# Three adjacent tensors of SBUF in another order: the split rows begin 128 bytes, not 64, beyond the ring's offset

## The chip, the cores and the metric

One Trainium2 chip, one core. The metric is the time on the device in microseconds for one execution of the whole program; less is better.

## What is computed

Three blocks run one after the other on one sequence of 256 tokens with 1024 features, all in float32.

```python
def reference(x, ...):
    x = first_block(x, ...)    # gated Fourier and convolution mixing, then experts
    x = second_block(x, ...)   # compressed, selected, windowed and block attention
    return third_block(x, ...) # two layers: four kinds of attention, then a gated FFN
```

The first block projects the normalised rows with a matrix of 1024 x 5632 (`w_in`), mixes them, adds the result to x and lets each of 16 experts work on 32 chosen tokens (three matrices of 8 MB each per expert). The second block projects with 1024 x 5912 columns and attends. Each layer of the third block projects with 1024 x 2720 columns, attends in four ways, and ends in a gated FFN of width 2816. Most of this is matrix products of 256 rows with weights that are used once.

## The kernel before

**Split products.** The dense products outside the experts are made of three TensorE products each. An operand is split into a high part, rounded to the type float32r, and a low part, the rest. `product` (L1503 to L1508) adds high by high, high by low and low by high into one PSUM bank. Two helpers call it: `cols3` (from L1545) takes 128 columns of weights as the stationary operand and moves 256 rows past them; `rows3` (from L1531) takes 128 rows as the stationary operand and moves 256 columns of weights past them. A piece of the projection is 48 TensorE products (2 halves x 8 slices of the contraction x 3), each with a weight load of its own. All of them go through `mm`, L1473.

```python
1505      (lh, ll), (rh, rl) = lhs, rhs
1506      mm(o, lh, rh, first, False)
1507      mm(o, lh, rl, False, False)
1508      return mm(o, ll, rh, False, last)
```

**The ring.** Weights land by DMA, issued by SyncE, in a ring of five slots of 16 KB per partition (six in the expert stage); the sixth holds two buffers for high parts. ScalarE casts a chunk of a slot into such a buffer (L695), VectorE subtracts it and leaves the low part in the slot itself (L704). Every slice of the ring that a product reads begins at a multiple of 512 bytes from the ring's start.

**The split rows, xR.** The rows that a block projects stand in xR, 16 KB per partition: eight slices of 256 tokens as high parts, then eight as low parts. ScalarE and VectorE write them. xR is the operand of the input projections of all three blocks, of the first block's output projection wo, the second block's wo2 and the third block's gate/up products (22 pieces a layer, gu0 to gu21, without a pause after the first). The same memory under the name x_moe takes one unit of the first expert's weights (L802).

**The other operands.** Rows for the remaining split products lie in the arena: fmR for wf (a piece has 24 products there) and convH and convL for wc in the first block, yR for wa and wb in the second, mixR for wo3 and actR for the down products in the third. actR begins 3 x 1024 + 48 words into the arena (L454).

**Order and waits.** The order of the work on each engine is written out by hand. In the first block TensorE goes through twenty pieces v0 to gb3 with products of another kind (the modulation vectors, small Fourier products) between most of them, then wf, wc and wo. In the second and third block, pieces are woven with attention jobs in parts of 6 or 12 products (`woven`, L180). In the third block gu0 starts, the transposes of the last rows come in after 18 of its products (`turn_raw`), then its other 30, then two products of ones with a diagonal, and then gu1 to gu21 in one stream of 1008 products, followed by the down products, 512 columns each.

**Allocation.** `sb` takes the next free columns of SBUF, `twice` takes them once and gives them two names (one for float32r). Each tensor's size is padded to whole 32 bytes per partition.

```python
299          ring, ring_r = twice("ring", RINGM * SLOT)
300          x = sb("x", TT * D).rearrange("p (t d) -> p t d", t=TT)
302          cst = sb("cst", a["c_kept"].shape[1])
303          vec1 = sb("vec1", 112)
304          vec2 = sb("vec2", 78)
305          stat = sb("stat", 512)
306          x_moe, xR = twice("xR", 2 * KT * T)
308          mt2 = sb("mt2", 2 * 512)
309          arena, arena_r = twice("arena", ARENA)
```

cst holds the constants (1162 columns of 4 bytes), vec1 and vec2 small vectors, one column of which is a scale or a bias, stat the statistics of norms and of softmax.

Of the kernel before, what the change touches and what calls it, by code (L numbers as in the profile page):

```python
# [280 lines left out]
def program(nc, a, cst_at, out):  # L281
    with ExitStack() as ctx:
        def sb(name, cols, parts=P):
            return ctx.enter_context(nc.sbuf_tensor(name, [parts, cols], F32))[:, :]
# [7 lines left out]
        def twice(name, cols):  # L292


            with nc.sbuf_tensor(name, [P, cols], F32) as t:
                t = t[:, :]
            return t, ctx.enter_context(nc.sbuf_tensor(name + "_r", [P, cols], F32R))[:, :]
# [2 lines left out]
        x = sb("x", TT * D).rearrange("p (t d) -> p t d", t=TT)  # L300

        cst = sb("cst", a["c_kept"].shape[1])
        vec1 = sb("vec1", 112)
        vec2 = sb("vec2", 78)
        stat = sb("stat", 512)
        x_moe, xR = twice("xR", 2 * KT * T)
        xR = xR.rearrange("p (c k t) -> p c k t", c=2, k=KT)
        mt2 = sb("mt2", 2 * 512)
        arena, arena_r = twice("arena", ARENA)
        psum = ctx.enter_context(nc.psum_tensor("psum", [P, 8, 512], F32))[:, :, :]  # L310
# [2435 lines left out]
```

## Time and profile before

| | us |
|---|---|
| median of 3 runs | 2134.13 (2130.15, 2134.13, 2134.3) |
| the profiled execution | 2127.52 |
| its span, first to last instruction | 2125.6 |
| TensorE busy | 1698.7 (80%), 13430 products |
| VectorE, ScalarE, GpSimd busy | 808.9, 646.7, 84.0 |
| DMA | 613.49 MB, 289 GB/s in the mean |

The stages in the span: the first block's dense part to about 260 us, the experts to about 1190 us, the second block to about 1445 us, the two layers of the third block to 1784 us and to the end. Matmuls are pipelined in the profile: the time given for one runs from its entry to a modelled end, and the next starts long before that end. The busy time of TensorE is the union of these.

### The profile page before, as it was taken

The numbers are of one execution on the slowest core, as the hardware profiler recorded it, in microseconds if no ns is written. First come the engines' busy times: TensorE is split into PE (matmuls) and PEld (weight loads), VectorE is DVE, ScalarE is ACT, GpSimd is POOL, SyncE is SP. The second block draws the span as 40 slices with busy tenths as digits, with TensorE's granted clock in tenths as the row PEclk, the third lists the DMA queues.
The fourth block names the chain that finished last, engine by engine and source line by source line (L and its number), as shares of the span: only waits on it lengthen the run. The fifth ranks groups of instructions, "written<-read, shape, count | busy, mean of one in ns | idle before, by whom it ended". The sixth has DMA issues, their size and how long they took to land.

```text
span 2125.6 us, 32653 instructions
## 1 busy us (share of the span) xinstructions
PE 1698.7 (80%) x13430; PEld 1230.6 (58%) x13430; DVE 808.9 (38%) x1592; ACT 646.7 (30%) x1144; POOL 84.0 (4%) x143
## 2 busy tenths in 40 slices
PE   5999975656665665666665799988999999999998
PEld 3889921211111221111111599988989988989996
DVE  2374621001101111100111457775656654666654
ACT  3334310000000000000000347654754434655433
POOL 2000010000000000000000200101100001000000
PEclk9999988877878778777778799999999999999999
DMA  9986789999999999999999853408065545146650
GB/s 367 334 317 230 287 366 428 429 429 427 429 429 429 429 429 429 427 429 428 429 429 429 321 199 120 140 18 285 21 197 165 195 170 179 53 139 189 198 179 20
DMA packets 152994, 613.49 MB, mean 289 GB/s; under 512 B 8816, under 2 KB 62138, under 8 KB 128312
## 3 DMA queue, kind: packets, MB, share of 16 engines
q1 hardware_dynamic: 148928, 604.47, 72.4%
q0 software_dynamic: 3200, 7.14, 1.2%
q8 instruction: 76, 1.25, 0.2%
q10 hardware_dynamic: 760, 0.39, 0.1%
q14 instruction: 30, 0.25, 0.0%
HBM read 610.88 MB, written 5.03 MB: 290 GB/s over the span
## 4 chain that ended last, share of the span: by engine, by line
PE 54%; DMA 38%; DVE 3%; ACT 1%; issue 1%; SPq 1%; DVEq 1%; POOL 0%; POOLq 0%; ACTq 0%
PE psum L1473 52%; DMA ring<-in_w_down_e 19%; DMA ring<-in_w_up_e 18%; DMA ring<-in_w_in 1%; PE psum L1843 1%; DVE ring_r L704 1%; SPq L750 0%; ACT arena L1070 0%; ACT ring_r L695 0%; PE psum L1578 0%; SPq L769 0%; DVE arena L2448 0%; POOL stat L945 0%; PE psum L2007 0%; PE psum L1992 0%
## 5 line engine op out<-in xcount | busy, mean ns | idle before, releaser
L1473 PE MATMUL psum<-ring,arena 128*32 128x512 f32 (+2 forms) x4314 | 537.6, 643 | 279.9 <-DMA ring<-in_w_up_e 128.1
L1473 PE MATMUL psum<-xR_r,ring_r 128*128 128x256 f32 x4416 | 542.9, 281 | 2.1 <-DVE xR_r L2087 1.3
L1473 PEld LDWEIGHTS psum<-xR_r,ring_r 128*128 128x128 f32 x4416 | 521.0, 188 | 12.7 <-issue 10.8
L1473 PEld LDWEIGHTS psum<-ring,arena 128*32 128x32 f32 x4314 | 155.3, 134 | 629.8 <-issue 211.9
L704 DVE TENSOR_TENSOR ring_r<-ring,ring_r 128x1024 fp32r<-128x1024 f32 (+2 forms) x332 | 377.9, 1172 | 192.0 <-ACT ring_r L695 191.3
L695 ACT CAST ring_r<-ring 128x1024 fp32r<-128x1024 f32 (+2 forms) x332 | 320.3, 1007 | 382.1 <-PE psum L1473 377.9
L1473 PE MATMUL psum<-arena 128*128 128x256 f32 (+7 forms) x1270 | 188.0, 374 | 21.2 <-DVE arena L2323 9.9
L2320 DVE TENSOR_TENSOR arena<-arena,psum 128x512 f32<-128x512 f32 x16 | 16.9, 1055 | 476.8 <-PE psum L1473 476.8
L1473 PE MATMUL psum<-ring_r,xR_r 128*128 128x256 f32 (+3 forms) x1344 | 170.8, 284 | 10.5 <-DVE xR_r L2072 6.9
L1473 PE MATMUL psum<-ring_r,arena_r 128*128 128x512 f32 (+1 forms) x912 | 168.2, 346 | 2.1 <-DVE mt L2699 2.1
L1473 PEld LDWEIGHTS psum<-ring_r,xR_r 128*128 128x128 f32 x1344 | 160.6, 191 | 13.2 <-DVE ring_r L704 7.2
L1473 PEld LDWEIGHTS psum<-ring_r,arena_r 128*128 128x128 f32 x912 | 145.6, 191 | 23.0 <-issue 2.5
L1473 PEld LDWEIGHTS psum<-arena 128*128 128x128 f32 (+4 forms) x1270 | 124.9, 178 | 54.8 <-issue 47.9
L2323 DVE TENSOR_TENSOR arena<-psum,arena 128x256 f32<-128x256 f32 x16 | 6.8, 425 | 289.4 <-PE psum L1473 289.4
L1228 ACT COPY arena<-psum 128x512 f32<-128x512 f32 x16 | 9.4, 586 | 324.3 <-PE psum L1762 324.3
L1224 ACT COPY arena<-psum 128x256 f32<-128x256 f32 x16 | 6.0, 372 | 282.6 <-PE psum L1473 282.6
L1226 ACT ACTIVATE arena<-psum 128x512 f32<-128x512 f32 x16 | 9.6, 597 | 226.9 <-PE psum L1473 226.9
L1290 ACT ACTIVATE arena<-arena,stat 128x256 f32<-128x256 f32 (+1 forms) x128 | 62.7, 490 | 41.6 <-DVE stat L2427 21.6
L1473 PE MATMUL psum<-arena_r,ring_r 128*128 128x256 f32 x480 | 57.6, 281 | 1.4 <-DVE ring_r L704 1.4
L1473 PEld LDWEIGHTS psum<-arena_r,ring_r 128*128 128x128 f32 x480 | 57.0, 188 | 1.8 <-DVE ring_r L704 1.8
L1301 ACT COPY arena<-psum 128x256 f32<-128x256 f32 (+1 forms) x112 | 38.9, 347 | 39.7 <-PE psum L1843 38.8
L2327 DVE TENSOR_TENSOR x<-psum,x 128x1024 f32<-128x1024 f32 x32 | 37.7, 1219 | 24.3 <-PE psum L1473 24.3
(270 smaller groups left out, 959.6 us busy)
## 6 DMA issues: line engine op xcount, KB each, us to landing
ring<-in_w_gate_e SPq DMA_DIRECT2D x64, 2048.0 KB, 25.9
ring<-in_w_down_e SPq DMA_DIRECT2D x63, 2048.0 KB, 26.4
ring<-in_w_up_e SPq DMA_DIRECT2D x62, 2048.0 KB, 24.9
ring<-in_w_in SPq DMA_DIRECT2D x30, 2048.0 KB, 12.5
ring<-in_w_ada SPq DMA_DIRECT2D x12, 2048.0 KB, 13.8
ring<-in_w_gate SPq DMA_DIRECT2D x22, 1024.0 KB, 5.5
ring<-in_w_up SPq DMA_DIRECT2D x22, 1024.0 KB, 8.2
ring<-in_w_down SPq DMA_DIRECT2D x10, 2048.0 KB, 7.8
```

The costliest lines, as they stand in the source:

```text
L695: nc.scalar.copy(high[:, k, :], w[:, k, :]).then_inc(c_high[blk], 1)
L704: nc.vector.tensor_tensor(low[:, k, :], w[:, k, :], high[:, k, :].bitcast(F32), ALU.subtract).then_inc(c_low[blk], 1)
L1224: nc.scalar.copy(xg, psum[:, 3, 0:T]).then_inc(e_xg, 1)
L1226: nc.scalar.activation(sil, psum[:, 0, :], ACT.Silu).then_inc(e_sil, 1)
L1228: nc.scalar.copy(hT.rearrange("p s n -> p (s n)"), psum[:, 3, :]).then_inc(e_hT, 1)
L1290: nc.scalar.activation(sbuf[:, b, 0:nk], sbuf[:, b, 0:nk], ACT.Exp, bias=jmin[:, b:b + 1], scale=-1.0, accum_out=jsum[:, b:b + 1]).then_in ...
L1301: nc.scalar.copy(d, psum[0:w[0], 6, 0:len(w) * P]).then_inc(probs, 1)
L1473: return nc.tensor.matmul(o, l, r, start=s, stop=e)
L1843: o = nc.tensor.transpose(psum[0:w, 6, c:c + P], sbuf[:, j % 4, at:at + w], ident)
L2320: v.tensor_tensor(gu.rearrange("p (s m) -> p s m", s=4), sil.rearrange("p (m s) -> p s m", s=4), psum[:, 1, :].rearrange("p (m s) -> p s m ...
L2323: v.tensor_tensor(ysb, psum[:, 2, 0:T], gate_y, ALU.mult).then_inc(e_y, 1)
L2327: v.tensor_tensor(x4_, psum[:, 4:8, t * T:t * T + T], x4_, ALU.add).then_inc(e_acc, 1)
```

## The change

The three tensors vec1, stat and xR change places: vec2 and xR follow the constants, vec1 and stat come behind xR. Nothing else is touched.

```diff
         cst = sb("cst", a["c_kept"].shape[1])
-        vec1 = sb("vec1", 112)
         vec2 = sb("vec2", 78)
-        stat = sb("stat", 512)
         x_moe, xR = twice("xR", 2 * KT * T)
         xR = xR.rearrange("p (c k t) -> p c k t", c=2, k=KT)
+        vec1 = sb("vec1", 112)
+        stat = sb("stat", 512)
         mt2 = sb("mt2", 2 * 512)
         arena, arena_r = twice("arena", ARENA)
```

## Rows read from the trace of the kernel before

**Rows 1.** The page's head and its first part: busy time of each engine.
```profile
span 2125.6 us, 32653 instructions
PE 1698.7 (80%) x13430; PEld 1230.6 (58%) x13430; DVE 808.9 (38%) x1592; ACT 646.7 (30%) x1144; POOL 84.0 (4%) x143
```

**Rows 2.** The page's fourth part: the chain that ended last, by engine.
```profile
PE 54%; DMA 38%; DVE 3%; ACT 1%; issue 1%; SPq 1%; DVEq 1%; POOL 0%; POOLq 0%; ACTq 0%
```

**Rows 3.** Groups by line and form: out<-moving,stationary, shapes, count, busy us, mean ns.
```profile
L1473 PE MATMUL psum<-xR_r,ring_r 128*128 128x256 f32 x4416 | 542.9, 281 | 2.1 <-DVE xR_r L2087 1.3 <-DVE ring_r L704 0.8
...
L1473 PE MATMUL psum<-ring_r,xR_r 128*128 128x256 f32 x1152 | 149.2, 285 | 10.5 <-DVE xR_r L2072 6.9 <-DVE xR_r L2066 2.2 <-DVE ring_r L704 1.1
```

**Rows 4.** TensorE's timeline inside seven streams: start us, length us, operands, count.
```profile
1609.82 110.44 PE L1473 MATMUL psum<-xR_r,ring_r 128*128 128x256 f32 x973
...
186.22 15.00 PE L1473 MATMUL psum<-xR_r,ring_r 128*128 128x256 f32 x126
...
202.83 9.89 PE L1473 MATMUL psum<-arena_r,ring_r 128*128 128x256 f32 x82
...
215.75 19.48 PE L1473 MATMUL psum<-arena_r,ring_r 128*128 128x256 f32 x164
...
1422.79 18.41 PE L1473 MATMUL psum<-ring_r,xR_r 128*128 128x256 f32 x161
...
1241.75 4.52 PE L1473 MATMUL psum<-ring_r,xR_r 128*128 128x256 f32 x37
...
1729.63 40.74 PE L1473 MATMUL psum<-ring_r,arena_r 128*128 128x512 f32 x179
```

**Rows 5.** Windows: length, busy of PE, PEld, DVE, ACT, POOL; PEclk, DMA share, GB/s.
```profile
1610.00:1720.00 110.00, 110.00 (x973) 110.00 (x973) 71.96 (x81) 45.58 (x51) 0.00 (x0) 1.00 0.58 192
185.00:201.00 16.00, 16.00 (x136) 15.84 (x135) 7.47 (x10) 6.91 (x12) 0.00 (x0) 1.00 0.51 178
203.00:213.00 10.00, 10.00 (x86) 10.00 (x86) 6.95 (x10) 5.53 (x9) 0.00 (x0) 1.00 0.98 342
...
1320.00:1390.00 70.00, 68.16 (x555) 65.65 (x553) 50.12 (x147) 41.85 (x108) 9.81 (x16) 0.99 0.39 120
...
1815.00:1890.00 75.00, 74.14 (x564) 68.17 (x562) 50.92 (x191) 50.38 (x125) 0.00 (x0) 1.00 0.08 28
```

**Rows 6.** TensorE's timeline of the first block: whole pieces.
```profile
55.55 5.61 PE L1473 MATMUL psum<-xR_r,ring_r 128*128 128x256 f32 x48
...
113.95 5.69 PE L1473 MATMUL psum<-xR_r,ring_r 128*128 128x256 f32 x48
...
121.43 5.93 PE L1473 MATMUL psum<-xR_r,ring_r 128*128 128x256 f32 x48
...
184.76 17.52 PE L1473 MATMUL psum<-xR_r,ring_r 128*128 128x256 f32 x144
...
248.49 5.72 PE L1473 MATMUL psum<-ring_r,xR_r 128*128 128x256 f32 x48
```

**Rows 7.** TensorE's timeline of the second block: two parts of a piece between attention jobs.
```profile
1350.29 1.61 PE L1473 MATMUL psum<-xR_r,ring_r 128*128 128x256 f32 x12
...
1352.43 1.66 PE L1473 MATMUL psum<-xR_r,ring_r 128*128 128x256 f32 x12
```

**Rows 8.** TensorE's timeline around the start of the gate/up stream, both layers.
```profile
1601.66 3.78 PE L1473 MATMUL psum<-xR_r,ring_r 128*128 128x256 f32 x30
1605.29 0.70 PE L1473 MATMUL psum<-arena,cst 128*128 128x256 f32 x2
1606.42 114.51 PE L1473 MATMUL psum<-xR_r,ring_r 128*128 128x256 f32 x1008 [0.43 <-DVE ring_r L704]
...
1940.79 114.51 PE L1473 MATMUL psum<-xR_r,ring_r 128*128 128x256 f32 x1008 [0.32 <-DVE ring_r L704]
```

**Rows 9.** Instructions on the tile stat: count, ns min/median/max, first and last start.
```profile
L2441 DVE RECIPROCAL stat<-stat x96: 151/153/160, 1276.3 to 1903.6; 128x1 f32<-128x1 f32 x96
```

**Rows 10.** DMA issues: count, KB each, median us to landing.
```profile
xR<-in_w_down_e SPq DMA_DIRECT2D x1, 2048.0 KB, 17.0
```

## The prediction

> **What bounds the kernel now.** I read the head of the page first. The span is 2125.6 us and TensorE is busy for 80% of it [rows 1]. The chain that ended last is TensorE for 54% and DMA for 38% [rows 2]. The DMA share is the stage of the sixteen experts, whose weights stream from HBM; the change does not touch it, except for one load named below. The TensorE share is almost all one line, L1473, the helper through which every product goes.
>
> The groups by form come next. In the split products (high by high, high by low, low by high) one operand lies in the ring and the other in the split rows: 4416 products move xR past ring weights, 1152 of the same width move the ring past xR weights [rows 3]. The mean of one, 281 or 285 ns, is a time from entry to modelled end and hides what matters, the step from one start to the next. That step comes from the timeline: in an unbroken run, take the length of the line less one product's own 0.28 us and divide by the count less one.
>
> Done for stretches, each inside a stream [rows 4], this gives, for 256 moving columns: (110.44-0.28)/972 = **113.3 ns** in the gate/up stream of a third-block layer; (15.00-0.28)/125 = **117.8 ns** in the first block's last pieces, same operands, same shape; (9.89-0.28)/81 = **118.6 ns** in the wf pieces; (19.48-0.28)/163 = 117.8 ns in the wc pieces; (18.41-0.28)/160 = 113.3 ns in wo2, where the ring moves. The down products, 512 columns, take (40.74-0.39)/178 = 226.7 ns, twice 113.3. The granted clock is 1.00, the 2.4 GHz level, in the fast stretch, the slow one and wf alike [rows 5], so the clock is not the difference. There are two states of a stream, 4.4 to 5.3 ns apart, and a stream keeps its state: whole pieces of 48 read 5.69 us or 5.93 us [rows 6], twelve woven products 1.61 or 1.66 us [rows 7]. What picks the state is the draw at a stream's start, behind a break. Of the first block's twenty pieces, from 55.55 to the three joined at 184.76 us, two are fast. The two gate/up streams, 1008 products each, are both fast, though the same piece gu0 just ahead of them starts with a slow 30 (3.78 us) [rows 8].
>
> **Where the operands lie.** Counted in bytes modulo 256 from the ring's start: ring, x and every slice of the ring used here are 0. The constants take 4672 (4648 padded to whole 32), vec1 448, vec2 320 (312 padded), stat 2048. Before, xR begins at their sum, 7488 = 29 x 256 + 64, so +64. After, at 4672 + 320 = 4992 = 19 x 256 + 128, so **+128**. What stands ahead of mt2 and the arena has the same sum, so both stay. In the arena: the rows of wa/wb (yR) and wo3 (mixR) at +64, the wf rows (fmR) at +128, the wc rows at +64 (high) and +128 (low), the down rows (actR) at 0.
>
> **The change part by part.** No instruction, wait, DMA or semaphore is added, removed or reordered, on any engine or queue. Three parts move.
> - vec1 and stat move to other addresses. Their instructions are of one or a few columns, such as 96 reciprocals with a median of 153 ns [rows 9]. I cost this at nothing: no row relates their duration to an address, and most stand beside matmuls on a TensorE that is 97 to 99% busy in the woven stages [rows 5].
> - xR as landing place of one expert load, once, 2 MB. I cost this at nothing too: it lands in the stretch in which the DMA queue works ahead of TensorE, and it is one of 16 x 12 = 192 units of this size. Were it 10% slower or faster, 1.7 us of its 17.0 us [rows 10] bounds it either way.
> - xR as operand of 4416 + 1152 products (and 192 narrower ones). This is the whole question. No stream of before has xR at +128, so I bound it by the rows. Best: every stream steps at 113.3. Worst: every one at wf's 118.6, the nearest row, since wf moves rows at +128 past ring weights at 0, just as xR will.
>
> What is there to win: apart from gate/up some 2400 products move xR, in about 50 pieces of 48. A slow piece costs 47 x 4.4 ns = 0.21 us; about 44 are slow, so 9 us. Of the products that move the ring past xR about a third are slow (an estimate from lines such as wo2 and the woven ones): 340 x 4.4 ns = 1.5 us. **Floor: 2127.5 - 10.5 = 2117 us.** What is there to lose: the gate/up streams, 2 x 1007 x 5.3 ns = 10.7 us; slow pieces that step at 118.6 in place of 117.8, 1.7 us; fast xR-weight streams turned slow, 680 x 5.3 ns = 3.6 us; the few fast pieces, 1.1 us. **Ceiling: 2127.5 + 17 = 2144.6 us.** TensorE waits little in these stages [rows 5], so either passes to the end nearly whole; in the first block the expert stream behind it starts with the ring slots that these pieces free.
>
> **Between the ends.** Streams that move xR (64 ahead of the ring) start fast in one case of ten, as the first block's pieces show. Streams that move the ring past xR (so 64 behind) settle fast more often: a wo line of the first block reads 5.72 us, which is fast, wo2 is fast, a piece at 1241.75 us steps at (4.52-0.28)/36 = 117.8 ns [rows 4, 6]; two of three is my estimate from such lines. +128 is as far from the one as from the other, and seen from either operand it is the same distance. I take the middle, 0.4 of all streams fast. Then the small xR pieces cost 0.6 x 2170 x 5.3 = 6.9 us where they cost 8.8 (-1.9); xR as weights 0.6 x 1020 x 5.3 = 3.2 where it cost 1.5 (+1.7); of the two gate/up streams one turns slow (+5.3). Sum +5.1 on this execution's own 2127.52 us (its span and 1.9 us around it): 2132.6. The median of the runs shown, 2134.13, lies 6.6 us above the profiled execution, which is about what one slow gate/up stream and a few pieces would make; I read the profile as a lucky draw and compare after with the median. **Forecast 2132 us, no difference that counts.** A measurement of this kernel can tell about 0.2%, 4.3 us, from no change: 2129.9 to 2138.4. The forecast's own range is 2127 (no gate/up stream slow) to 2138 (both).
>
> TensorE: Matmul & The Clock Gate of the Trainium skill (section "Step-by-step: what each phase is for") says that loading the next weights takes no SBUF read bandwidth from the running matmul, as the two have separate read ports. By that rule the offset between the operands cannot matter and the whole sum is 0. The trace does not agree as it stands: one shape with one pair of operands steps at 113.3 or 117.8 ns at one clock.
>
> **The rivals.**
> - *Faster.* At +128 most draws are fast: eight in ten, gate/up still both. Small pieces 8.8 down to 0.2 x 2170 x 5.3 = 2.3, weights 1.5 down to 1.1: 2127.5 - 6.9 = **2121 us**. For it: the share of fast streams differs with the offset, and at 0 the down stream runs fast [rows 4]. Against it: wf, the one stream at +128, is slow through all of its 96.
> - *Slower.* Place: the first products behind the break that two products of another kind make at 1605.29 us, and its like in the second layer [rows 8], where the gate/up streams draw their state. Price: 5.3 us each. With nine in ten draws slow, as wf says, it is +10.7 for both, +1.5 for small pieces, +3.4 for weights: **2143 us**. It decides once both gate/up streams are slow; with one, the loss stays within 0.2%. Against it: wf followed a slow stream without a break, so its state may be inherited, not drawn.
> - *The offset plays no part*, and the state is drawn by the entry's timing alone: before's own draws again, **2132 us**, the middle of runs and profile.
>
> **How the numbers follow.** Forecast (a mixture around 0.4) 0.34, faster 0.30, slower 0.27, no part 0.09. Of the mixture a quarter falls below 2129.9 and some 0.05 above 2138.4. So faster 0.30 + 0.08 = 0.38; same 0.21 + 0.09 = 0.30; slower 0.27 + 0.05 = 0.32. The range takes in the middle of the faster case and that of the slower one: 2119 to 2144.
>
> **What would show it.** In the profile after, the gate/up lines of 1008 decide first: 114.5 us if fast, 119 to 120 if slow. Then the first block's pieces of 48: 5.69 against 5.93 or more, and how many of the twenty are fast. wf, wc, wa/wb and down, whose operands stay, must read as now. I am wrong if a third step appears at +128, under 113.3 or over 119 ns, if products of unmoved operands change, or if TensorE's gain in the first block is lost in the expert stage's DMA.

## The result and the profile after

The change made the kernel slower: 2145.37 us median of five runs (2143.12 to 2146.39) against 2133.95 us of before (2130.15 to 2134.30, five runs). The ratio is 1.0057, with an interval of 1.0043 to 1.0072. The forecast was 2132 us with a range up to 2144; the time lies 1.4 us beyond it. A ratio, here and below, is to executions of before measured together with the kernel (their medians were 2133.95 to 2135.36 us), and it need not be the quotient of two medians.

The page of after begins as follows; TensorE's busy time is up by 18.6 us on [rows 1], the span (of an execution that took 2146.39 us) by 19.0. About half of this is a matter of the one profile of before that [rows 1] shows: its two longest streams were fast, and in two later profiles of before they are slow (below).

```profile
span 2144.6 us, 32653 instructions
...
PE 1717.3 (80%) x13430; PEld 1251.4 (58%) x13430; DVE 809.5 (38%) x1592; ACT 646.8 (30%) x1144; POOL 83.9 (4%) x143
```

The groups by form of after (out<-moving,stationary, shapes, count, busy us, mean ns, idle before) answer to [rows 3]:

```profile
L1473 PE MATMUL psum<-xR_r,ring_r 128*128 128x256 f32 x4416 | 557.0, 285 | 2.0 <-DVE xR_r L2087 1.2 <-DVE ring_r L704 0.8
...
L1473 PE MATMUL psum<-ring_r,xR_r 128*128 128x256 f32 x1152 | 153.4, 289 | 9.6 <-DVE xR_r L2072 6.2 <-DVE xR_r L2066 2.1 <-DVE ring_r L704 1.1
...
L1473 PE MATMUL psum<-ring_r,arena_r 128*128 128x512 f32 x528 | 120.3, 389 | 2.1 <-DVE mt L2699 2.1
...
L1473 PE MATMUL psum<-arena_r,ring_r 128*128 128x256 f32 x480 | 58.5, 283 | 1.4 <-DVE ring_r L704 1.4
```

The last of these groups (wf, wc, wa and wb) read in before:

```profile
L1473 PE MATMUL psum<-arena_r,ring_r 128*128 128x256 f32 x480 | 57.6, 281 | 1.4 <-DVE ring_r L704 1.4
```

The products that use xR took 14.1 and 4.2 us more, 18.3 of the 18.6 us. The down products, whose operands stayed, read 120.3 us in both profiles. The group of wf to wb took 0.9 us more, but its operands stayed and its streams settle at the same steps: in after the first ten products of wa came at the lower level of TensorE's clock (1.2 GHz, the 0.50 in the row below, with the columns of [rows 5]) and stepped at 213 ns, while in before that level ended with the first of them.

```profile
1396.50:1398.50 2.00, 2.00 (x11) 2.00 (x10) 2.00 (x4) 1.98 (x3) 0.00 (x0) 0.50 0.03 8
```

Where an operand moved the step inside a stream changed, and nowhere else, as TensorE's timeline of after shows inside streams (start us, length us, operands, count; the lines answer to [rows 4, 6, 8]):

```profile
114.84 6.00 PE L1473 MATMUL psum<-xR_r,ring_r 128*128 128x256 f32 x48
...
122.62 5.97 PE L1473 MATMUL psum<-xR_r,ring_r 128*128 128x256 f32 x48
...
189.73 10.96 PE L1473 MATMUL psum<-xR_r,ring_r 128*128 128x256 f32 x91
...
205.75 10.48 PE L1473 MATMUL psum<-arena_r,ring_r 128*128 128x256 f32 x87
...
217.83 19.36 PE L1473 MATMUL psum<-arena_r,ring_r 128*128 128x256 f32 x163
...
1428.82 18.44 PE L1473 MATMUL psum<-ring_r,xR_r 128*128 128x256 f32 x154
...
1613.51 119.76 PE L1473 MATMUL psum<-xR_r,ring_r 128*128 128x256 f32 x1007 [0.43 <-DVE ring_r L704]
...
1740.69 41.64 PE L1473 MATMUL psum<-ring_r,arena_r 128*128 128x512 f32 x183
...
1954.47 119.87 PE L1473 MATMUL psum<-xR_r,ring_r 128*128 128x256 f32 x1008 [0.32 <-DVE ring_r L704]
```

With the prediction's formula the first block's last pieces now step at (10.96-0.28)/90 = 118.7 ns, wo2 at (18.44-0.28)/153 = 118.7; the gate/up lines of 1008 grew from 114.51 to 119.87 us, 5.4 us each. wf (10.48-0.28)/86 = 118.6, wc 19.08/162 = 117.8 and down (41.64-0.39)/182 = 226.6 are what they were. Not one stream with xR settles at 113.3 any more: its steps run in fixed cycles, in most streams 119, 115, 118, 122, 120 ns (mean 118.65), in others such as 121, 119 or 120, 123, 117 (mean 120). The clock is no part of these steps; the windows over these streams show the granted clock at 1.00, the 2.4 GHz level:

```profile
1615.00:1725.00 110.00, 110.00 (x929) 110.00 (x928) 69.57 (x79) 45.06 (x50) 0.00 (x0) 1.00 0.54 177
188.00:202.00 14.00, 14.00 (x120) 14.00 (x120) 6.94 (x10) 5.74 (x11) 0.00 (x0) 1.00 0.47 165
...
1429.00:1447.00 18.00, 18.00 (x154) 18.00 (x154) 9.79 (x15) 8.30 (x18) 1.28 (x3) 1.00 0.28 96
```

For the comparison of runs below I use one measure, worked out from the starts of all products in a trace: the **excess**, the sum over neighbouring products of one stream (starts under 125 ns apart) of the time above 113.33 ns. It is 8.75 us in before and 22.79 in after for the products that move xR, 1.68 and 5.68 us for those that move the ring past xR: 18.0 us more, where the span grew by 19.0.

### The profile page after: what moved, and what is told of

It reads as the page before. It is cut to its first block, busy times and chain, and to the rows that moved or that the text cites. A ratio compares the mean times of both kernels' runs of the same rounds, so it can differ in the third digit from the quotient of the medians.

```text
span 2144.6 us, 32653 instructions
## 1 busy us (share of the span) xinstructions
PE 1717.3 (80%) x13430; PEld 1251.4 (58%) x13430; DVE 809.5 (38%) x1592; ACT 646.8 (30%) x1144; POOL 83.9 (4%) x143
## 4 chain that ended last, share of the span: by engine, by line
PE 55%; DMA 38%; DVE 3%; ACT 1%; issue 1%; SPq 1%; DVEq 1%; POOL 0%; POOLq 0%; ACTq 0%
PE psum L1473 53%; DMA ring<-in_w_down_e 19%; DMA ring<-in_w_up_e 18%; DMA ring<-in_w_in 1%; PE psum L1843 1%; DVE ring_r L704 1%; SPq L750 0%; ACT arena L1070 0%; PE psum L1578 0%; ACT ring_r L695 0%; SPq L769 0%; DVE arena L2448 0%; POOL stat L945 0%; PE psum L2007 0%; PE psum L1992 0%
## 5 line engine op out<-in xcount | busy, mean ns | idle before, releaser
L1473 PE MATMUL psum<-xR_r,ring_r 128*128 128x256 f32 x4416 | 557.0, 285 | 2.0 <-DVE xR_r L2087 1.2
L1473 PEld LDWEIGHTS psum<-xR_r,ring_r 128*128 128x128 f32 x4416 | 534.8, 189 | 12.6 <-issue 10.7
```

The lines of the kernel that those rows point to most:

```text
L1473: return nc.tensor.matmul(o, l, r, start=s, stop=e)
```

## The experiments

**Which distance.** Three kernels put xR at other distances from the ring, and a fourth keeps after's distances while everything lies 64 bytes higher. The first one moves vec1 ahead of xR too, so that xR begins at 4672 + 448 = 5120, a multiple of 256 (+0):

```diff
         cst = sb("cst", a["c_kept"].shape[1])
         vec1 = sb("vec1", 112)
-        vec2 = sb("vec2", 78)
-        stat = sb("stat", 512)
         x_moe, xR = twice("xR", 2 * KT * T)
...
+        vec2 = sb("vec2", 78)
+        stat = sb("stat", 512)
```

> The constants and vec1 ahead of xR, so that xR begins at 0 within 256 bytes of the ring's start; nothing else differs from before. Theory (the step of a stream is set by the offset between its two operands within 256 bytes; at 128 there is no state of 113.3 ns, at 0 there is nothing but that one, as in the down stream): pieces of 48 read 5.6 to 5.7 us, the gate/up lines of 1008 114.5 us, nearly all streams of xR step at 113.3 ns, and the time is 10 us or more under before, about 2120 us. Rival A (what made the changed kernel slow is that vec1 and stat moved): with vec1 back ahead of xR and stat behind, part of the 11 us stays, 2137 to 2145 us. Rival B (a lottery at each stream's start, whatever the offset): a mixture as before, 2128 to 2136 us.

Measured: 2148.11 us, ratio to before 1.0054 (1.0037 to 1.0071). Neither the theory's 2120 us nor the times of its two rivals came. At distance 0 every stream with xR steps at about 120 ns, so it is not the fast place that the down stream's 226.7 ns [rows 4] had suggested. The gate/up lines of this run:

```profile
1613.33 121.21 PE L1473 MATMUL psum<-xR_r,ring_r 128*128 128x256 f32 x1008 [0.43 <-DVE ring_r L704]
...
1954.76 121.22 PE L1473 MATMUL psum<-xR_r,ring_r 128*128 128x256 f32 x1008 [0.33 <-DVE ring_r L704]
```

The second leaves only vec1 (448 bytes, 192 modulo 256) ahead of xR, and puts cst, vec2 and stat behind it (+192):

```diff
+        vec1 = sb("vec1", 112)
+        x_moe, xR = twice("xR", 2 * KT * T)
...
         cst = sb("cst", a["c_kept"].shape[1])
-        vec1 = sb("vec1", 112)
         vec2 = sb("vec2", 78)
         stat = sb("stat", 512)
-        x_moe, xR = twice("xR", 2 * KT * T)
```

> vec1 alone ahead of xR, so that xR begins at 192 within 256 bytes of the ring's start. Theory: the two roles change places against before, since 192 seen from the ring is 64 seen from xR. Streams that move xR should then mostly settle at 113.3 ns (before, one in ten did), streams that move the ring past xR mostly stay at 117.8; gate/up fast; about 2124 us. Rival B (a lottery whatever the offset): shares of fast streams as before, 2128 to 2136 us. Rival C (any offset that is no multiple of 256 is slow in time): no fast stream, 2143 us or more.

Measured: 2125.54 us, ratio 0.9947 (0.9929 to 0.9965): faster than both. About half of the products that move xR now step at 113.3, where the theory had expected most; of the two gate/up streams of the profiled execution one was drawn fast and one slow. Apart from gate/up, xR moving was fast in about one product of ten in before and is in about half of them here. The ring past xR, which in the profile of before was fast in more than half of its products, is fast in a fifth. So the two roles swap in the main, as they must if only the moving operand's place less the weights' counts.

```profile
1599.99 114.53 PE L1473 MATMUL psum<-xR_r,ring_r 128*128 128x256 f32 x1008 [0.43 <-DVE ring_r L704]
...
1934.47 118.99 PE L1473 MATMUL psum<-xR_r,ring_r 128*128 128x256 f32 x1008 [0.32 <-DVE ring_r L704]
```

The third keeps before's distance of 64, but with xR straight behind the constants and vec1, vec2 and stat behind xR:

```diff
         cst = sb("cst", a["c_kept"].shape[1])
+        x_moe, xR = twice("xR", 2 * KT * T)
...
         vec1 = sb("vec1", 112)
         vec2 = sb("vec2", 78)
         stat = sb("stat", 512)
-        x_moe, xR = twice("xR", 2 * KT * T)
```

> Only the constants ahead of xR; vec1, vec2 and stat all behind it. xR keeps its 64 within 256 bytes but lies 2816 bytes lower, so its offset within 512 bytes changes from 320 to 64. Theory (the offset within 256 bytes decides, and the place of the small tables plays no part): as before, 2128 to 2136 us, streams of xR at 113.3 or 117.8 ns, none at 118.6 or 120. Rival A (the move of vec1 and stat costs the time): as the changed kernel, 2143 to 2147 us. Rival D (the offset within 512 bytes counts): steps that before does not show.

Measured: 2132.91 us, ratio 0.9992 (0.9981 to 1.0002), and only steps of 113.3 and 117.8; of the two gate/up streams one was drawn fast and one slow. So moving the small tensors costs nothing that these runs can tell, and what matters of the distance is its value modulo 256: here it is 64 modulo 512, where before has 320.

The fourth is after with 64 unused bytes ahead of the ring; its name says lower, but all tensors lie 64 bytes higher:

```diff
+        sb("pad16", 16)
         ring, ring_r = twice("ring", RINGM * SLOT)
```

> The changed kernel with 64 unused bytes ahead of the ring: every tensor lies 64 bytes higher, all distances between them stay. Theory (the distance between the two operands decides): as the changed kernel, 2143 to 2147 us, streams of xR at 118.6 to 120 ns, wf at 118.6. Rival E (xR is slow because the changed kernel puts its start on a whole multiple of 256 bytes of SBUF): xR now starts at 64 within 256 bytes, and the streams of xR are again at 113.3 or 117.8 ns, 2128 to 2136 us.

Measured: 2145.27 us, ratio 1.0044 (1.0027 to 1.0060), gate/up lines of 119.89 us and an excess of 22.69 and 5.66 us, after's values. At this distance, then, a shift of both operands by 64 bytes changes nothing: their distance counts, not their places.

**A map of distances.** A kernel of its own measures the step alone, one weights' buffer and one moving buffer, with nothing else running:

```python
            at = (k % KT) * width + off
            return nc.tensor.matmul(psum[:, bank, 0:width], w[:, k % KT, (k // KT % 2) * P:(k // KT % 2) * P + P],
                                    mv[:, at:at + width], start=True, stop=True)
```

> This kernel computes nothing of the reference: it holds one set of rounded weights and one moving buffer in SBUF and runs streams of 40 products of 128x128 by 128x256, six for each of 17 distances between the two operands (0 to 256 bytes in steps of 16, moving less weights, modulo 256), entered back to back, behind one to three products 128 wide, or behind a handshake with VectorE; then 24 products 512 wide at the distances 0, 64, 128 and 192, four entries each. Nothing is moved by DMA while they run. Theory (the distance modulo 256 alone sets the step): 0, 128 and 256 give 118.6 to 120 ns at every entry and never 113.3; 64 gives mostly 117.8, some entries 113.3; 192 mostly 113.3, some 117.8; the distances between are not known, a value under 113 or one state for good at some of them would show a better place. The 512-wide products at 226.7 ns at all four. Rival (the steps come from what else runs in the kernel: DMA writes into SBUF, the splitting engines, semaphores): all 17 distances look alike, 113.3 or 117.8 whatever the distance. Second rival (the place within 128 bytes of either operand, not a distance): here, with weights at one fixed place, it can't be told from the theory; e4 spoke against it.

Measured, as the mean of a stream's last 20 steps, for six entries each (an entry is one start of a stream behind one of the things named above):

```
distance  ns at the six entries           distance  ns at the six entries
   0      120.0 (6)                         144     118.65 (5), 116.65 (1)
  16      116.65 (4), 118.65, 120.0         160     117.35 (3), 118.65 (3)
  32      116.7 (4), 117.75 (2)             176     119.15 to 119.4 (6)
  48      118.3 (6)                         192     113.3 (4), 117.75 (2)
  64      117.8 (5), 113.3 (1)              208     116.65, 118.8 to 119.5 (5)
  80      118.3 (3), 120.0 (3)              224     118.05 to 118.5 (6)
  96      120.0 (6)                         240     116.9 to 117.3 (6)
 112      113.35 (6)                        256     120.0 (6)
 128      118.65 (5), 120.15 (1)
```

The kernel's four values (0, 64, 128, 192) come out as in the kernel, with no DMA into SBUF and no other engine at work while a stream runs, so the rival falls: the pace comes from TensorE's own work. A window inside one of the streams shows PE and PEld alone (behind them VectorE, GpSimd, the clock at 1.00, the DMA share and GB/s):

```profile
289.00:292.00 3.00, 3.00 (x29) 3.00 (x28) 0.00 (x0) 0.00 (x0) 1.00 0.00 0
```

And there is one distance at which every entry ends fast, 112. TensorE's timeline inside five of the streams, in the order of the distances 0, 64 (the fast entry), 64 (a slow one), 112 and 128:

```profile
76.62 2.92 PE L70 MATMUL psum<-mv,w 128*128 128x256 f32 x23
...
192.84 2.88 PE L70 MATMUL psum<-mv,w 128*128 128x256 f32 x24
...
198.05 2.99 PE L70 MATMUL psum<-mv,w 128*128 128x256 f32 x24
...
289.32 3.00 PE L70 MATMUL psum<-mv,w 128*128 128x256 f32 x25
...
319.82 3.01 PE L70 MATMUL psum<-mv,w 128*128 128x256 f32 x24
```

At 112 a stretch of 3.00 us holds 25 products, (3.00-0.28)/24 = 113.3 ns; at 0 one of 2.92 us holds 23, 120.0 ns. A part of the expectation failed: the 512-wide products are not indifferent. They settle at 226.7 to 227.2 ns at distance 0 and at 228.8 to 233.3, 232.4 and 233.3 ns at 64, 128 and 192. In that order (at 64 the slowest entry):

```profile
579.63 4.01 PE L70 MATMUL psum<-mv,w 128*128 128x512 f32 x17
...
602.26 3.90 PE L70 MATMUL psum<-mv,w 128*128 128x512 f32 x16
...
625.21 4.11 PE L70 MATMUL psum<-mv,w 128*128 128x512 f32 x17
...
648.22 3.90 PE L70 MATMUL psum<-mv,w 128*128 128x512 f32 x16
```

This fits the fast down stream, whose rows lie at 0; and 0 is among the worst places of this scan for 256 columns and the best of those tried for 512.

The next kernel is the same scan at other distances, in steps of 4 bytes.

> The kernel of e5 with other distances (56, 60, 68, 72, 100 to 124, 132 to 156, 184 to 200 bytes, in steps of 4; the 512-wide products at 16, 112, 144 and 240). It computes nothing of the reference. Question: is 112 bytes, at which all six entries of e5 ended at 113.35 ns, a single point or part of a band, and is there a distance whose negative is at 113.3 too (the products with the split rows as weights see the negative of what the products with them as moving operand see). Theory (a step is set by the distance in bytes, smoothly, since both reads walk through the same 256 bytes): 108 and 116 also end at 113.3 at all entries, 100 and 124 at some; 144 less 8 and plus 8 stay at 116 to 119. Rival (the distance counts in blocks of 16 bytes or more): 100, 104, 108 read as 96 does (120.0), 116, 120, 124 as 112 does (113.35).

Both readings failed. 108 stands at 120.0 and 116 at 122.4 to 122.9 ns at all entries, so 112 is neither in a band nor in a block of 16. Of the twenty distances none ends below 117.2; the worst, 196, ends at 123.3. The best are 60 (117.2 to 117.6), 156 (117.8) and 140 (118.35). At 112 the 512-wide products end at 226.7 ns once and near 231 three times; at 144 they stand at 233.3. Distances 108 and 116:

```profile
241.54 2.92 PE L70 MATMUL psum<-mv,w 128*128 128x256 f32 x23
...
272.46 2.99 PE L70 MATMUL psum<-mv,w 128*128 128x256 f32 x23
```

**The map put to use.** xR at 112: behind the constants (64), and 12 words into its own tensor, 48 bytes.

```diff
         cst = sb("cst", a["c_kept"].shape[1])
+        x_moe, xR = twice("xR", 2 * KT * T + 16)
+        x_moe, xR = x_moe[:, 12:12 + 2 * KT * T], xR[:, 12:12 + 2 * KT * T]
...
-        stat = sb("stat", 512)
-        x_moe, xR = twice("xR", 2 * KT * T)
+        stat = sb("stat", 496)
```

> The kernel before with the split rows 112 bytes beyond the ring's offset (constants ahead of them, 12 words of their own tensor left unused; the small tensors stand behind them and the statistics lose 16 unused words, so the arena stands where it stood). Theory (e5's row for 112 holds in the kernel too): every stream with the rows moving ends at 113.3 ns after at most some ten steps, both gate and up streams among them, whatever the entry; the streams with the rows as weights (distance 144) stand at 116.6 to 118.7. In time: the rows-moving excess over 113.3 ns goes from 8.75 us in the profiled execution of before to about 3, that of the rows as weights from 1.7 to about 6, so a span near 2126 us; the median, which in before is 8 us above its profiled run's span, near 2127 and with less spread between executions. Rival (e5's fast place belongs to its own order of tiles): no 113.3 in the kernel, and 2143 to 2148 us as with the distances 0 and 128. Second rival (an offset that is no multiple of 64 costs the engines that write the rows): the streams are fast but ACT's and VectorE's writes of the rows get longer and eat the gain.

Measured: 2123.74 us, ratio 0.9949 (0.9936 to 0.9961); the theory had expected about 2127. Every piece or stream of 24 or more products that moves xR, but one of 24, settles at 113.3 ns, whatever its entry; it needs up to about a dozen steps, so the woven parts of 12 products mostly end before. The excess of the products that move xR is 4.19 us (expected: about 3). The ring past xR runs in cycles such as 119, 115, 121, 119, 126 ns, so here steps up to 130 ns are counted: 6.45 us (expected: about 6). Its pieces of 48 and wo2 all step at 120.0 ns, for wo2 (19.96-0.28)/164, more than the 116.6 to 118.7 that the scan had at 144: the same distance gives another cycle in the kernel than in the scan, and no run shows why. ACT's and VectorE's writes into xR kept their durations (473 and 479 ns against 472 and 478), which rules out the second rival. A piece of 48 that read 5.93 us in before [rows 6], wo2, and both gate/up streams:

```profile
121.35 5.75 PE L1474 MATMUL psum<-xR_r,ring_r 128*128 128x256 f32 x48
...
1421.29 19.96 PE L1474 MATMUL psum<-ring_r,xR_r 128*128 128x256 f32 x165
...
1607.05 114.56 PE L1474 MATMUL psum<-xR_r,ring_r 128*128 128x256 f32 x1008 [0.44 <-DVE ring_r L705]
...
1941.54 114.56 PE L1474 MATMUL psum<-xR_r,ring_r 128*128 128x256 f32 x1008 [0.32 <-DVE ring_r L705]
```

**Narrower weights.** This asks whether the moving read alone sets the pace, or the loading of the next weights beside it.

```diff
-            return nc.tensor.matmul(psum[:, bank, 0:width], w[:, k % KT, (k // KT % 2) * P:(k // KT % 2) * P + P],
+            return nc.tensor.matmul(psum[0:n, bank, 0:width], w[:, k % KT, (k // KT % 2) * P:(k // KT % 2) * P + n],
                                     mv[:, at:at + width], start=True, stop=True)
```

> The kernel of e5 with other loops; it computes nothing of the reference. Streams of 40 products with a moving operand of 128x256, six entries each, at the distances 0, 64, 112, 128 and 192, first with weights of 128 columns, then of 64, then of 32. Theory (the two reads of SBUF, the one for the loading of the next weights and the one of the moving operand, get in each other's way, and the distance says how often): with 64 columns the load is half as long, with 32 a quarter, so the part above 113.3 shrinks with it: at distance 0 from 120 to about 116 to 117 with 64 columns and 115 with 32, at 64 from 117.8 to about 115.5 and 114.4, while 112 stays at 113.3. Rival (the moving read alone runs at a pace that its own address sets, whatever the weights): each distance gives the same step with 128, 64 and 32 columns.

```
distance   128 columns            64 columns                    32 columns
   0       120.0 (6)              113.35 (5), 116.7             117.8 (4), 113.35 (2)
  64       117.8 (5), 113.35      116.7 (5), 113.35             116.65 (3), 113.35 (2), 120.0
 112       113.3 (6)              115.5 to 116.7 (5), 120.0     113.35 (6)
 128       118.65 (4), 120.1 (2)  116.7 (6)                     113.35 (4), 115.5 (2)
 192       117.75 (5), 113.3      119.1 (5), 113.35             113.3 (4), 116.65 (2)
```

The rival falls: with one distance and one moving operand the step changes with the width of the weights. The theory's size fails as well: the part above 113.3 does not shrink with the width. (The loads took 191, 134 and 108 ns in the mean from entry to modelled end, so by these rows they are not half and a quarter as long either.) At 112, the best place for 128 columns, 64 columns are worse. That it is the load which takes part is likely but not shown by itself: with fewer columns of weights each product also writes fewer partitions of PSUM. In the timeline, 64 columns at the distance 0, then at 112 the slowest of the six entries and a usual one:

```profile
216.88 2.88 PE L71 MATMUL psum<-mv,w 128*64 128x256 f32 x24
...
271.12 2.92 PE L71 MATMUL psum<-mv,w 128*64 128x256 f32 x23
...
275.91 2.94 PE L71 MATMUL psum<-mv,w 128*64 128x256 f32 x24
```

What is left is this: a stream falls into a rhythm, and the rhythm depends on the distance and on both widths. That it arises between the reads of the two operands is the reading that fits best; no run looks at the reads themselves. The best place is found by measuring, not by a formula that these runs give. The entries at 192 also warn: four of six fast in the first scan, one of six here, with the same products just ahead in all but the first entry.

**The first block's other rows at 112.** e7, with the Fourier and convolution rows at 112 as well:

```diff
+        pl(12)
         v_at = pl.at
...
+        pl(48)
         b_at = pl.at
```

> e7, and three more split tensors 112 bytes beyond the ring's offset: the Fourier rows, and the high and low rows of the convolution (12 and 48 unused words ahead of them in the arena, whose later tensors of the first block move along by 48 or 240 bytes). The other tensors stand as in e7. Theory: the 480 products with the arena's rows moving go from 117.8 to 118.6 ns to 113.3 after some ten steps at each of their streams: their excess over 113.3 from 2.2 us to about 0.4, so 1.8 us less than e7, a median near 2122 us and 0.994 of before; nothing else moves. Rival (112 is fast for the split rows only, by the way their tiles follow each other): their excess stays at 2.2 us and the time at e7's 2123.7.

The excess of the arena's moving rows fell from 2.18 to 0.87 us (expected: about 0.4); wc's step went from (18.42-0.28)/154 = 117.8 in e7 to (18.52-0.28)/161 = 113.3 ns. The expectation counted 480 products, but 192 of them are those of wa and wb in the second block, whose rows this edit leaves at 64. They still step at (7.93-0.28)/65 = 117.7 ns, and nearly all of the 0.87 us is theirs. First wc in e7, then wc and a part of wa and wb in e9:

```profile
212.78 18.42 PE L1474 MATMUL psum<-arena_r,ring_r 128*128 128x256 f32 x155
```

```profile
212.75 18.52 PE L1476 MATMUL psum<-arena_r,ring_r 128*128 128x256 f32 x162
...
1402.26 7.93 PE L1476 MATMUL psum<-arena_r,ring_r 128*128 128x256 f32 x66
```

So 112 is fast for the first block's rows too. The median of 2123.95 us, ratio 0.9949 (0.9937 to 0.9961), cannot be told from e7's; the 1.3 us of excess saved is less than the spread of either (2120.58 to 2124.20, and 2121.86 to 2128.18).

**Before, twice more.** The same kernel (one empty line more in its text), to see what its first profile had drawn.

> The kernel before, unchanged, profiled a second time: the profile the prediction was made on lies 6.5 us below the median of its runs. Theory (at the distance 64 a long stream draws its step at entry, and the draws differ between executions): some of the two gate and up streams (1008 products each) stand at 117.8 ns here, 4.5 us for each, and the excess of the rows-moving products over 113.3 ns is 13 to 18 us in place of 8.75. Rival (the profiled execution differed elsewhere, in the expert stage that waits for weights): both streams at 113.3 and an excess of 8 to 9 us, with the expert stage some us longer.

> The kernel before, unchanged, profiled a third time. The same as for the second: by the theory the draws of the two gate and up streams are not the same in all three profiles; by the rival they are.

Measured: 2137.41 and 2133.52 us. All four gate/up streams stand at 117.8 ns, 118.99 us for each line; the excess of the products that move xR is 17.77 and 17.89 us in place of 8.75. The first block's twenty pieces drew the same as in the first profile, the same two fast; the long streams are what differs most. What settles a draw, no run shows. e10's first gate/up stream and e11's first:

```profile
1608.35 118.99 PE L1474 MATMUL psum<-xR_r,ring_r 128*128 128x256 f32 x1008 [0.43 <-DVE ring_r L705]
```

```profile
1604.05 118.98 PE L1474 MATMUL psum<-xR_r,ring_r 128*128 128x256 f32 x1008 [0.43 <-DVE ring_r L705]
```

With these as the start, e7's time nearly comes out: its two excesses together lie about 10 us under those of e10 and e11, and its median lies 11.6 us under that of the executions of before beside it. The expected 2127 us had started from the lucky profile.

The time by stage, from the starts of the products that bound it (in brackets the excess of all 256-wide split products in it, for e7 with steps up to 130 ns):

```
us             to wo's end  experts  to gate/up    gate/up 1     between      gate/up 2
before         259.9 (5.1)  939.7    407.0 (6.2)   114.0 (0.0)   220.4 (1.5)  114.0 (0.0)
before, e10    261.5 (5.9)  941.0    406.1 (6.8)   118.5 (4.5)   219.5 (1.6)  118.5 (4.5)
before, e11    260.5 (5.1)  938.1    405.6 (6.8)   118.5 (4.5)   219.9 (2.1)  118.5 (4.5)
after          262.7 (8.1)  938.3    412.7 (9.6)   119.4 (5.4)   221.6 (2.5)  119.4 (5.4)
after, e4      263.1 (8.2)  940.6    408.3 (9.0)   119.4 (5.4)   220.7 (2.5)  119.4 (5.4)
xR +0, e1      263.6 (9.0)  939.3    410.7 (10.3)  120.7 (6.7)   220.7 (2.6)  120.7 (6.7)
xR +192, e2    258.6 (4.4)  938.0    403.6 (4.9)   114.0 (0.0)   220.5 (1.6)  118.5 (4.5)
xR +112, e7    258.8 (3.9)  940.8    407.7 (7.5)   114.1 (0.1)   220.4 (1.6)  114.1 (0.0)
```

Against e10 and e11, after loses 2 to 3 us in the first block, about 1 at each gate/up stream and 3 in the woven stage by the excess. That makes 8 us of excess where the medians differ by 11.4. In the profiled execution of after the stage between the experts and gate/up took 4 us more than its excess explains; e4, with the same distances, took 408.3 us there. The clock bears on this: in that stage the lower level was granted for 34 us in the profile of after and for 20 us in e4, e10 and e11 (24 in before's), which the rows of after and e4 show as a mean of 0.96 and 0.97. How much of the 4 us it makes, no run splits off.

```profile
1201.00:1613.50 412.50, 393.51 (x3098) 377.41 (x3098) 261.83 (x672) 229.75 (x509) 39.22 (x58) 0.96 0.44 146
```

```profile
1203.70:1611.80 408.10, 387.25 (x3099) 371.52 (x3099) 261.72 (x672) 229.75 (x509) 39.21 (x58) 0.97 0.44 146
```

Where the other 3 us of the medians are stays open.

## Why the prediction was wrong

**Two states, 113.3 and 117.8 ns, drawn at entry.** Right for the distance 64, wrong as a general picture. At 128 and at 0 no stream steps at 113.3, at 112 nearly all that move the rows settle there, and some distances have steps of their own up to 123 ns. The prediction named a step over 119 ns as a sign against it, and there it is.

**"Between the ends ... I take the middle, 0.4 of all streams fast."** This is the step that failed. It took the share of fast streams to change evenly with the distance, with 128 halfway between 64 and its opposite 192. The map shows no such thing: 108, 112 and 116 read 120.0, 113.35 and 122.5 ns. The share at 128 is 0, in the kernel and in the scan. In the sum's own terms: the small pieces were to change by -1.9 us and changed by +3.3, xR as weights by +1.7 and by +4.0, the gate/up streams by +5.3 and by +10.7, so +18.0 us in place of +5.1. The one row of before at that distance, wf's 118.6 ns [rows 4], was named the nearest for the ceiling, but the forecast did not go by it, and the text against the slower rival says that wf might have inherited its state from the stream before. It had not: the scan shows 118.65 ns at distance 128 for five of six entries and 120.15 for the sixth.

**The bounds.** The ceiling of 2144.6 us lay 17.1 us above the profile that it started from; the excess grew by 18.0. That the profiled execution of after took 2146.39 us, only 1.8 us more, is in part luck: it is the slowest of its five, and before's was a lucky draw. The terms, predicted and measured: gate/up 10.7 and 2 x 5.4 = 10.7 us; the other pieces that move xR 1.7 + 1.1 = 2.8 and 14.0 - 10.7 = 3.3; xR as weights 3.6 and 4.0. The rival "slower", 2143 us, came true with its place, its price and its sign that both gate/up streams turn slow, though it reckoned with one draw in ten fast and there was none; it had a chance of 0.27. The range ended 0.6 us below its own ceiling.

**"I read the profile as a lucky draw."** Right, e10 and e11 show it, though for a reason of another size: both have two slow gate/up streams, where the prediction reckoned with one (e3, at the same distance, has one). But the text then put this into the comparison alone and not into the sum. With the 17.8 us of excess of e10 and e11 at the start in place of 8.75, the same ceiling is a loss of some 8 us. The comparison would then have been a median of 2134 with two long streams at 117.8 against one with them at 118.6 or more, which cannot come out below before unless some streams at 128 step at 113.3.

**vec1, stat and the load into xR at nothing.** Right. e3 moves all three and lies within 0.9981 to 1.0002. In after the 96 reciprocals read 153 ns, as in [rows 9], and the load 16.7 us, against 17.0 in [rows 10]:

```profile
L2441 DVE RECIPROCAL stat<-stat x96: 152/153/163, 1279.7 to 1917.3; 128x1 f32<-128x1 f32 x96
```

```profile
xR<-in_w_down_e SPq DMA_DIRECT2D x1, 2048.0 KB, 16.7
```

**The rule of the Trainium skill** (TensorE: Matmul & The Clock Gate, "Step-by-step: what each phase is for"), that loading the next weights takes no SBUF read bandwidth from the running matmul, would have made the sum 0. The runs do not agree with what the prediction drew from it: the distance between the two operands alone moves the step from 113.3 to 123.3 ns, and the width of the weights moves it at one distance from 120.0 to 113.35. Where in the chip the two operands meet, no run here shows.

## What to carry to other kernels

Where a kernel streams float32r products with new weights for each, read the step from start to start inside a stream, and treat the distance between moving rows and weights modulo 256 bytes as a parameter to be measured in the kernel itself, separately for each width and each role: in these runs 112 was best for rows of 128 x 256 that move, 0 for 128 x 512, while the products that hold the rows at 112 as weights stepped at 120.0. A row of the trace that already has the new distance is worth more than a mean between two others. Before a small change is forecast, look at whether the profiled execution is a usual one: here its two longest streams were drawn fast, 9 us that neither of the two other profiles of the same kernel had.

## What the runs showed that I had not expected

- One distance, 112 bytes, brings streams of 128 x 256 products with 128 columns of weights to 113.3 ns from any entry, after up to about a dozen steps (all but one of 24 products in the kernel), while 4 bytes to either side it is 120.0 and 122.5.
- 512-wide products depend on the distance too: 226.7 to 227.2 ns at 0, up to 236.7 at 240, 4%.
- Narrower weights are not always better: at 112, weights of 64 columns step at 115.5 to 120.0 ns where 128 columns step at 113.3.
- A kernel with xR at 112 takes 2123.74 us and one at 192 takes 2125.54, both faster than before and after, without any instruction changed.
